# A two-model transformer kernel on one core: its first transfers put in another order

**Trace summary.** How to read it: one execution, slowest core, us unless ns; L and a number is a source line. 1 busy time by engine, 2 the same in 40 slices (tenths; PEclk the granted TensorE clock), 3 DMA queues, 4 the chain that set the end, 5 groups by cost and what they waited for, 6 DMA issues and landing times. The chain is left out here.

```text
span 2757.7 us, 44213 instructions
## 1 busy us (share of the span) xinstructions
PE 2596.7 (94%) x17162; PEld 2301.2 (83%) x17162; DVE 1857.5 (67%) x3038; ACT 1101.2 (40%) x1758; POOL 0.2 (0%) x4
## 2 busy tenths in 40 slices
PE   7998999999899969999989999999999999988898
PEld 6888999888899968888887688887888888877898
DVE  7787665678766569677676559677674555676665
ACT  3454653446455343222342533222342232345453
POOL 0000000000000000000000000000000000000000
PEclk9999999999999989999999999999999999999999
DMA  7545467554546726555533026455543543431474
GB/s 220 153 142 188 149 188 201 153 161 143 173 152 188 211 77 197 151 155 165 168 74 91 1 62 200 149 157 164 169 124 98 148 137 113 101 92 38 131 217 121
DMA packets 560573, 394.58 MB, mean 143 GB/s; under 512 B 52294, under 2 KB 523236, under 8 KB 560228
## 3 DMA queue, kind: packets, MB, share of 16 engines
q1 hardware_dynamic: 560356, 391.65, 48.3%
HBM read 390.57 MB, written 1.05 MB: 142 GB/s over the span
## 5 line engine op out<-in xcount | busy, mean ns | idle before, releaser
L867 ACT CAST w_hi<-raw 128x1024 fp32r<-128x1024 f32 (+3 forms) x670 | 599.3, 944 | 621.0 <-PE bank L2131 449.2
L1226 DVE TENSOR_TENSOR w_lo<-raw,w_hi 128x1024 fp32r<-128x1024 f32 (+3 forms) x670 | 704.9, 1094 | 164.7 <-ACT w_hi L867 160.9
L2131 PE MATMUL bank<-h_hi,w_hi 128*128 128x512 f32 (+1 forms) x1688 | 589.7, 349 | 28.4 <-DVE h_lo L1241 17.6
L2131 PE MATMUL bank<-h_lo,w_hi 128*128 128x512 f32 (+1 forms) x1688 | 581.7, 345 | 0.0
L2131 PE MATMUL bank<-h_hi,w_lo 128*128 128x512 f32 (+1 forms) x1688 | 581.5, 344 | 0.0
L2131 PE MATMUL bank<-x_hi,w_hi 128*128 128x256 f32 x1344 | 387.2, 288 | 32.0 <-DVE x_lo L1241 13.2
L2131 PEld LDWEIGHTS bank<-h_hi,w_hi 128*128 128x128 f32 x1688 | 320.2, 190 | 80.4 <-issue 25.7
L2131 PE MATMUL bank<-x_lo,w_hi 128*128 128x256 f32 x1344 | 379.0, 282 | 0.0
L2131 PE MATMUL bank<-x_hi,w_lo 128*128 128x256 f32 x1344 | 378.5, 282 | 0.0
L2131 PEld LDWEIGHTS bank<-h_hi,w_lo 128*128 128x128 f32 x1688 | 320.2, 190 | 38.9
L2131 PEld LDWEIGHTS bank<-h_lo,w_hi 128*128 128x128 f32 x1688 | 320.4, 190 | 37.6 <-issue 0.2
(11 more groups left out here) (294 smaller groups left out, 3908.3 us busy)
## 6 DMA issues: line engine op xcount, KB each, us to landing
raw<-in_ffn_w_in SPq DMA_DIRECT2D x176, 512.0 KB
raw<-in_mod_w SPq DMA_DIRECT2D x60, 1024.0 KB
raw<-in_ffn_w_out SPq DMA_DIRECT2D x64, 704.0 KB
raw<-in_w_in SPq DMA_DIRECT2D x40, 1024.0 KB
raw<-in_w_ff_in SPq DMA_DIRECT2D x32, 1024.0 KB
raw<-in_w_ff_out SPq DMA_DIRECT2D x32, 1024.0 KB
xs<-in_mod_w SPq DMA_DIRECT2D x12, 1024.0 KB, 5.7
raw<-in_w_out SPq DMA_DIRECT2D x8, 1024.0 KB
```

The costliest lines, as they stand in the source:

```text
L867: act.copy(w_hi[s][:, w], raw[at % SLOTS][:, w]).then_inc(hi_made, c.did(hi_made))
L1226: dve.tensor_tensor(w_lo[s][:, w], raw[r][:, w], w_hi[s][:, w].bitcast(F32), ALU.subtract).then_inc(signal, c.did(signal))
L2131: ins = pe.transpose(o, l, r) if transpose else pe.matmul(o, l, r, start=start, stop=stop)
```

**Starting point.**

- time, median of 3 runs: 2756.33 us (2755.09 to 2758.96)
- profiled execution: span from first to last instruction: 2757.7 us; the page gives no other time of it
- TensorE busy (matmul): 94% of the span
- VectorE, ScalarE busy: 67%, 40%
- share of the 16 DMA engines' time: 48.3% in the queue that all transfers use
- granted TensorE clock, mean: 0.981

**Computes.**

```python
for i in range(DEPTH):                         # first model
    h = x @ w_in[i]
    (fq, fk, fv, ff_logit, sq, sk, sv, dq, dk, dv, iq, ik, iw, g) = split_cols(h)
    log_f = jax.nn.log_sigmoid(ff_logit + b_forget[i])
    ...
    x = layer_norm(DEEPNORM_ALPHA * x + merged @ w_out[i], ln1_g[i], ln1_b[i])
    ...
cond_x = jax.nn.silu(c)                        # second model
cond_c = jax.nn.silu(c_ctx)
for layer in range(DEPTH):
    mx = jnp.split((cond_x @ mod_w[layer] + mod_b[layer])[:, None, :], N_MOD, axis=-1)
    ...
```

**Modification.** The order of the first transfers and of the first work on each engine is another:

- SyncE issues `cst`, then x in two halves of 512 columns with a semaphore each, and goes on to the weight chunks.
- ScalarE issues the small tables (15 transfers now, as those of the two layers are joined for `norm_g_2` and `mod_b_2`) and `phase`, right behind its table load. It then makes two x_hi, casts the first chunk, makes the other six x_hi as the quarters of x arrive, and casts the second chunk.
- VectorE hands out its credits first, clears only the 50 columns of the third chunk's buffer that no transfer fills, signals each quarter of x by itself, and makes the first chunk's w_lo behind the first x_lo.
- The waits for `phase_in` and `cond_made` move from the beginning to the instructions that read what they stand for.

```diff
@@ SyncE
-            sp.dma_start(x_tok[:, :, :], dram["x"][0].rearrange("(t p) d -> p t d", p=P)).then_inc(x_in, 16)
-            rows = 0
-            for l in range(LAYERS):
-                for name in ("ln1_g", "ln1_b", "ln2_g", "ln2_b"):
-                    sp.dma_start(rows_a[rows:rows + KT, :], dram[name][l].rearrange("(t p) -> t p", p=P)).then_inc(rows_in, 16)
...
-            sp.dma_start(phase[:, :], dram["constants"][:, N_FIXED:N_FIXED + N_PHASE]).then_inc(phase_in, 16)
+            for cols, arrived in ((slice(0, D // 2), x_in), (slice(D // 2, D), x_rest_in)):
+                sp.dma_start(x_tok[:, :, cols], dram["x"][0][:, cols].rearrange("(t p) d -> p t d", p=P)).then_inc(arrived, 16)
             sp.wait_ge(raw_set, c.value(raw_set, 1))
@@ ScalarE
+            def small_tables():
+                rows = 0
+                for l in range(LAYERS):
+                    for name in ("ln1_g", "ln1_b", "ln2_g", "ln2_b"):
+                        act.dma_start(rows_a[rows:rows + KT, :], dram[name][l].rearrange("(t p) -> t p", p=P)).then_inc(rows_in, 16)
+                        rows += KT
...
+                act.dma_start(phase[:, :], dram["constants"][:, N_FIXED:N_FIXED + N_PHASE]).then_inc(phase_in, 16)
+
+            def first_hi(q):
+                act.wait_ge(inputs_ready, c.next(inputs_ready))
+                for k in (2 * q, 2 * q + 1):
+                    do(ACT.Copy, x_hi[:, k, :], xs[:, k, 0:S]).then_inc(x_hi_made, c.did(x_hi_made))
+
             load_exp_and_ln()
+            small_tables()
+            first_hi(0)
+            prep(0)
+            for q in range(1, 4):
+                first_hi(q)
+            prep(1)
             act.wait_ge(raw_set, 1)
-            act.wait_ge(inputs_ready, c.next(inputs_ready))
-            for k in range(KT):
-                do(ACT.Copy, x_hi[:, k, :], xs[:, k, 0:S]).then_inc(x_hi_made, c.did(x_hi_made))
-            prep(1)
@@ VectorE
-            for s in range(SLOTS):
-                dve.memset(raw[s][:, :], 0.0).then_inc(v_step, c.did(v_step))
+            c.credit(lo_made, SLOTS)
+            for s in (d_free, s_free, t_free, v_free, p_room):
+                c.credit(s)
+            part = QK_ORDER.index(5)
+            idle_cols = raw[part][:, :].rearrange("p (k n) -> p k n", k=KT)[:, :, IW_COL + IDX_HEADS:P]
+            dve.memset(idle_cols, 0.0).then_inc(v_step, c.did(v_step))
...
-            inputs(0)
-            bump(inputs_ready)
+            for q in range(4):
+                inputs(0, (q,))
+                bump(inputs_ready)
             for k in range(KT):
+                if k == 1:
+                    prep(0)
                 lo(x_lo[:, k, :], xs[:, k, 0:S], x_hi[:, k, :], x_hi_made, x_lo_made)
...
-            dve.wait_ge(phase_in, 16)
@@ VectorE, in turned_tiles (ropes)
                     cs, sn = (cos_a, sin_a) if t == T_SQ4 else (cos_b, sin_b)
+                    dve.wait_ge(phase_in, 16)
@@ TensorE
             pe.wait_ge(x_in, 16)
-            inputs(x_tok)
+            inputs(x_tok, range(0, 2))
+            pe.wait_ge(x_rest_in, 16)
+            inputs(x_tok, range(2, 4))
             pe.wait_ge(rows_in, 16 * N_ROWS_DMA)
...
-            pe.wait_ge(phase_in, 16)
-            pe.wait_ge(cond_made, c.next(cond_made))
@@ TensorE, in mod_product
+                pe.wait_ge(cond_made, 1)
@@ TensorE, ahead of the attention script
+                pe.wait_ge(phase_in, 16)
                 for what, a in SCRIPT:
```

More of the change, by code:

```diff
@@ L416 @@
 N_PHASE2 = sum(PHASE2_CONSTS.values()) - 512
-N_ROWS_DMA = 4 * LAYERS + LAYERS + 1 + LAYERS + 4
+N_ROWS_DMA = 4 * LAYERS + 1 + 1 + 1 + 4
 PER_PASS = {'layers': {'a_free': 40,
@@ L673, in build @@
         stored, y_copied = sem("stored"), sem("y_copied")
+        x_rest_in = sem("x_rest_in")
         block = ctx.enter_context(nc.Block())
@@ L912, in load_exp_and_ln @@
                     act_func_set_id=EXP_LN_SET, name=nc.get_next_instruction_name(), engine=mybir.EngineType.Activation))
+            def small_tables():
[4 more added lines that the diff above has]
+                        rows += KT
+                act.dma_start(rows_a[rows:rows + 24 * LAYERS, :], dram["norm_g_2"].rearrange("l a (t p) -> (l a t) p", p=P)).then_inc(rows_in, 16)
+                rows += 24 * LAYERS
+                act.dma_start(rows_a[rows:rows + KT, :], dram["final_norm_g_2"].rearrange("(t p) -> t p", p=P)).then_inc(rows_in, 16)
+                act.dma_start(rows_m[0:72, :, :], dram["mod_b_2"].rearrange("l (t p) -> t l p", p=P)).then_inc(rows_in, 16)
+                act.dma_start(rows_d[0:4, :], dram["mla_q_norm_2"][0].rearrange("(t p) -> t p", p=P)).then_inc(rows_in, 16)
+                act.dma_start(rows_d[4:6, :], dram["mla_kv_norm_2"][0].rearrange("(t p) -> t p", p=P)).then_inc(rows_in, 16)
+                act.dma_start(rows_d[6:14, :], dram["c_2"][0].rearrange("(t p) -> t p", p=P)).then_inc(rows_in, 16)
+                act.dma_start(rows_d[14:22, :], dram["c_ctx_2"].rearrange("(t p) -> t p", p=P)).then_inc(rows_in, 16)
+                act.dma_start(phase[:, :], dram["constants"][:, N_FIXED:N_FIXED + N_PHASE]).then_inc(phase_in, 16)
[3 more added lines that the diff above has]
+                    do(ACT.Copy, x_hi[:, k, :], xs[:, k, 0:S]).then_inc(x_hi_made, c.did(x_hi_made))
             c.credit(a_free)
             load_exp_and_ln()
+            small_tables()
[4 more added lines that the diff above has]
+            prep(1)
             act.wait_ge(raw_set, 1)
-            act.wait_ge(inputs_ready, c.next(inputs_ready))
-            for k in range(KT):
-                do(ACT.Copy, x_hi[:, k, :], xs[:, k, 0:S]).then_inc(x_hi_made, c.did(x_hi_made))
-            prep(1)
             act.wait_ge(cond_ready, c.next(cond_ready))
@@ L1281, in pair @@
                 return t.rearrange("p (t s) -> p t s", t=2)
-            for s in range(SLOTS):
-                dve.memset(raw[s][:, :], 0.0).then_inc(v_step, c.did(v_step))
+            c.credit(lo_made, SLOTS)
[4 more added lines that the diff above has]
+            dve.memset(idle_cols, 0.0).then_inc(v_step, c.did(v_step))
             dve.memset(one, 1.0).then_inc(v_step, c.did(v_step))
-            dve.wait_ge(c.last, c.own())
             dve.memset(cond_st[:, :], 0.0).then_inc(v_step, c.did(v_step))
             dve.wait_ge(c.last, c.own())
-            c.credit(lo_made, SLOTS)
-            for s in (d_free, s_free, t_free, v_free, p_room, raw_set):
-                c.credit(s)
+            c.credit(raw_set)
             c.seen[a_free] = 1
```

11 lines of the change are left out of this document (removed).

**Estimate beforehand.** TensorE was taken as the bound from its first weight product at 24.07; the earlier chunk moves that to 14.35, saving 9.7 us, other terms hidden or nothing: 2746.6 us on the median, range 2743.5 to 2754.5.

**After the run.** The edit hardly moved the run time (-0.2%).

| | before | after |
|---|---|---|
| time, median (22 runs each, same chip) | 2755.9 us | 2750.56 us |
| lowest to highest | 2745.04 to 2765.52 | 2743.6 to 2756.65 |
| ratio of the times | | 0.998, 95% interval 0.9971 to 0.999 |
| profiled execution, span | 2757.7 us | 2748.9 us |
| first product with a weight | 24.07 | 19.43 |

The change is worth about 5.3 us on the medians, where 9.7 were summed. 2750.56 lies in the forecast range only because that reaches down to the fourth rival, at 2754.5; the chain of the sum did not lead there. The prediction counted less than 5.5 us as no change, with the chance 0.26, and 5.3 falls there; 22 runs a side still tell it from none. The two lowest rows say where the rest of the sum is missing: TensorE's start came forward by 4.64 us and not by 9.7, and the stages behind it followed (54.78 - 50.21 = 4.57).

What follows compares the result with a forecast made beforehand.

Steps and rivals of the forecast that it cites:

- the fourth rival: Before TensorE's first product: ScalarE's tables land late, first product at 21.9, gain 2.2 us, 2754.1 us; chance 0.10.
- Memsets gone: VectorE's start: two 1.76 us clears go, the third shrinks; TensorE then waits for x itself, there at 5.0.
- ScalarE's 16 issues hidden: ScalarE's start: tables and phase at 0.349 us each, 5.6 us, done by 6.4 or 7.7, before the first chunk lands.
- First chunk: First weight transfer, issued right behind x near 3: lands at 10.8, bounds 9.7 to 12.5, phase delaying it.
- From landing to TensorE: First chunk's cast and w_lo, 3.44 us plus 0.1 for releases: first product at 14.35, saving 9.7 us (8.0 to 10.8).
- TensorE's first product waits for tables: Sign named beforehand, at the first weight product: if this wait is seen, the prediction is wrong.
- Hidden work behind the start: Beside the first product: seven x_lo hidden at 0.52 us each; second chunk's w_lo hidden with 0.5 us to spare.
- the cap of about 10 us: At the running sum's transposes (54.78): the bias load bf, landing at 37.3, caps the gain at 10.0 us.
- Moved waits cost nothing: cond_made and phase_in waits moved to their readers, ahead of modulation products, script and rope: long fulfilled there, worth nothing.
- The second: At the start: ScalarE's issues stand behind SyncE's blocked one; TensorE starts at 18.2, gain 5.9 us, 2750.4 us; chance 0.17.
- The third: DMA stream does not move: cap 7.0 us, TensorE stands 2.7 us at the running sum, gain 5.25, 2751.1; chance 0.12.
- the fifth: ScalarE's start: an issue costs more; at 2.86 us each TensorE starts at 51.4, 27.3 us lost, 2783.7 us; chance 0.06.

Runs made afterwards that it cites:

- e4: e1 with the phase table issued by ScalarE behind the first chunk's casts instead of ahead of them; -9.0 us against before, ratio 0.9961.
- e7: e4 with fifteen unread transposes of x on TensorE, while it waits for the tables and the first w_lo; -11.3 us against before, ratio 0.9957.
- e3: The changed kernel with the sixteen small loads issued by SyncE again, between x and the weights; -4.0 us against before, ratio 0.9976.
- e9: e4 with the bias load early and the second weight chunk held by SyncE until the first has landed; -6.5 us against before, ratio 0.9975.
- e1: The changed kernel with the small tables transposed into a bank of the s ring instead of the d ring; -11.3 us against before, ratio 0.9958.
- e6: The changed kernel with VectorE's table-column copies moved behind the first w_lo, ahead of the seven remaining x_lo; -9.1 us against before, ratio 0.9968.

**Why the prediction was half right.**

- *Memsets gone*: right. x's transposes wait for x alone (5.81, forecast 5.0), the first xs is there at 7.62 (forecast 6.8). x landed 0.8 later than estimated.
- *ScalarE's 16 issues hidden*: right, though each cost more. (7.16 - 0.83) / 15 = 0.42 us each against 0.349 assumed, done at 7.52, in the bounds of 6.4 to 7.7.
- *First chunk*: 11.47 for 10.8, in its bounds (9.7 to 12.5), but not for the reason given: without phase beside it, it still landed at 11.40 (e4).
- *From landing to TensorE*: **the step that failed.** The duration of cast and w_lo is right to the hundredth (14.91 - 11.47 = 3.44). Wrong is that this alone stands between landing and start: the step put the column copies of the tables, and with them the freeing of the d ring, among what the new order passes by. The term missing is 4.4 us: from 14.91 plus 0.1 for the release to 19.43, made of seven x_lo (3.60), three copies (0.58) and the gaps. With the 0.67 of the landing this is the 5.08 between 14.35 and 19.43. The rows were there: the earlier trace rows show the copies behind x_lo, and the code's first claim of a bank waits for them. What misled me is that this wait was covered in the trace before by a later one, the condition. The prediction named "TensorE's first product waits for tables" as a sign that it is wrong; that sign came, through the copies of the tables and not through their transfer.
- *Hidden work behind the start*: the second chunk's w_lo and the x_lo held TensorE neither in after nor in the kernels that start at 15 at the slow pitch; at the full pitch of e7 the x_lo set its pace. The bias was to land at 37.3 and to hold VectorE 3.8 us; in e4 the addition began at 37.19, after 3.00 us, and the cap of about 10 us was not reached by any kernel (9.24 at most, at `chosen`).
- *Moved waits cost nothing*: they cost nothing, and yet the sum did not see that they are what makes the order pay (3.36 of 4.64 alone).
- *Rivals.* The second comes nearest in time, 2750.4, by luck, for its mechanism is wrong: while SyncE's issue of 3.91 us was blocked (3.92 to 7.83), ScalarE issued seven transfers, 0.28 to 0.44 us each, and an eighth, of 48 rows, that began just ahead took 0.95. The eight took 3.45 us together, where SyncE took 2.43 for the same ones in e3. That extra microsecond is not the price of SyncE's blocked issue: in e9 SyncE issues nothing between 3.01 and 11.57, and the same issues of ScalarE are as slow there, 3.13 us for the first seven against 3.09 in after. What it is the price of is not shown. By the rule of the Trainium skill (Perfetto Trace Analysis, "DMA Instruction — HWDGE (DVE, Sync)"), that the shared generator of descriptors is locked until all of an instruction's are made, ScalarE's issues should have stood for as long as SyncE's blocked issue was making its own; this trace does not agree with a lock through the 3.91 us. The tables as a wait (fourth) are there, 1.98 us ahead of 11.71, but early enough to cost nothing. The third and the fifth did not come.

**What to carry to other kernels.**

When a wait is taken away, write down every other wait of the instruction behind it, those of the buffer bookkeeping too, each with the time at which it is fulfilled in the new order: the gain reaches to the latest of them and no further. Work that is put ahead of something on an engine puts that something later, so look for who reads it, however small it is: here three copies of 0.6 us in all were worth 3.6 us, and a move of a few lines brought them. Where executions of the same program differ by more than the change is worth, compare moments of the trace near the change, and let many runs say the time.

**What the runs showed of the hardware.**

- The first 1024 KB chunk, issued at 2.54 behind x, landed between 11.05 and 11.68 in eight of nine traces (12.82 in e1), whether phase and the second chunk followed close behind it or not.
- ScalarE's issues were no slower beside a SyncE issue that was blocked for 3.91 us (after) than without any SyncE issue (e9): 3.09 and 3.13 us for the same seven.
- TensorE's slow pitch at its start is not always what the granted clock of the row says: 16 products in 3.53 us at 1.00 before, 18 in 3.95 at 0.50 after. The stretch at this pitch lasted from 2.9 (e6) to 5.3 us (e1, e9). From the first product to `chosen` it took 30.45 us in e3, with 15 products at this pitch, and 31.39 in e1, with 24: nine products more at 0.21 instead of 0.113 us make about 0.9 (an estimate).
- Behind that stretch, with TensorE busy throughout and the granted clock at 1.00, the same products came 0.113 us apart in some stretches and 0.118 in others (108 and 104 of them from 20 to 32 us, in e4 and e7). No run shows what decides it.
- The same program's later 2700 us differed by up to 10 us from one execution to the next.
